# Two 32-blocks of a triangular inverse as one 64x64 block-diagonal product in a chunked RWKV-7 recurrence

### What is the reference?

```python
def step(state, inp):
    r_t, w_t, k_t, v_t, a_t, b_t = inp
    sa = jnp.einsum('bhvk,bhk->bhv', state, a_t)
    state = (state * w_t[:, :, None, :] + sa[..., None] * b_t[:, :, None, :]
             + v_t[..., None] * k_t[:, :, None, :])
    return state, jnp.einsum('bhvk,bhk->bhv', state, r_t)
```

### Which lines change?

The two 32x32 blocks of a matrix are handled in one product. The intermediate `X` becomes 64 columns wide and block-diagonal: ScalarE writes it in two copies, each scaled by a 0/1 column that clears the rows of the other block. The masks of the levels, and the tiles that are masked with them, become 64 columns wide as well. In the second batch `X` is now the stationary operand, and the product is added to the transposed inverse `TTs`; the other form, `Ts`, is then obtained by the transpose, where before the addition went to `Ts` and `TTs` was obtained by the transpose. To make room, `rhs` shares its memory with `PQ`, with one more wait, and the small constants move into another tile.

```diff
+    own = i % CH // 32 == j % CH // 32
+    for k in range(4):
+        t[:, CT["levels"] + k // 2] += np.where(own & (j // CH == k % 2), upper(2 << k), 0)
...
-        NTd, NTm = sb("NTd", (P, NB, CH)), sb("NTm", (P, NB, 3, B))
-        X, TTs, Ts, T64 = sb("X", (P, NB, B)), sb("TT", (P, NB, B)), sb("T", (P, NB, B)), sb("T64", (P, NB, CH))
-        rhs, PQ = sb("rhs", (P, NB, P)), sb("PQ", (P, NB, P))
+        NTd, NTm = sb("NTd", (P, NB, CH)), sb("NTm", (P, NB, 3, CH))
+        X, TTs, Ts, T64 = sb("X", (P, NB, CH)), sb("TT", (P, NB, B)), sb("T", (P, NB, B)), sb("T64", (P, NB, CH))
+        PQ = sb("PQ", (P, NB, P))
+        rhs = PQ
...
             def correction(t, k):
                 wait(act, t, "X", k + 1)
-                act.activation(flat(X[:]), BD[:, 0:2 * P], ACT.Copy).then_inc(s["Xe"], 1)
+                for h in range(2):
+                    act.activation(X[:, :, h * B:(h + 1) * B], BD[:, 0:2 * P].rearrange("p (b n) -> p b n", n=B), ACT.Copy,
+                                   scale=g.misc(5 + h)).then_inc(s["Xe"], 1)
...
+                wait(act, l, "HY")
                 natural(t, "an", rhs[:, :, 0:HD].rearrange("p (e j) n -> p j e n", e=2), q4(BB).rearrange("p j (e n) -> p j e n", e=2))
...
             def inverse(t, k):
                 wait(dve, t, "TX", k + 1)
-                wait(dve, t, "Te", k + 1)
-                dve.tensor_tensor(flat(Ts[:]), BD[:, 2 * P:4 * P], flat(Ts[:]), ALU.add).then_inc(s["Te"], 1)
-                wait(dve, t, "Te", k + 2)
-                dve.transpose(flat(TTs[:]), flat(Ts[:])).then_inc(s["TTe"], 1)
+                if k:
+                    wait(dve, t, "TTe", k)
+                dve.tensor_tensor(flat(TTs[:]), BD[:, 2 * P:4 * P], flat(TTs[:]), ALU.add).then_inc(s["TTe"], 1)
+                wait(dve, t, "TTe", k + 1)
+                dve.transpose(flat(Ts[:]), flat(TTs[:])).then_inc(s["Te"], 1)
...
-                dve.tensor_tensor(X[:], NTd[:, :, 0:B], over(level(0), NB), ALU.mult).then_inc(s["NTm"], 1)
+                dve.tensor_tensor(X[:], NTd[:], over(levels[:, 0, :], NB), ALU.mult).then_inc(s["NTm"], 1)
                 queries(l, 1)
-                dve.tensor_tensor(NTm[:], NTd[:, :, 0:B].unsqueeze(2).to_broadcast([P, NB, 3, B]), upper_levels, ALU.mult).then_inc(s["NTm"], 1)
+                dve.tensor_tensor(NTm[:], NTd[:].unsqueeze(2).to_broadcast([P, NB, 3, CH]), upper_levels, ALU.mult).then_inc(s["NTm"], 1)
...
                 for e, j, b in blocks:
-                    for q in quads:
-                        last = pe.matmul(BD[q, b * B:(b + 1) * B], NTm[q, b, k - 1, :] if k else X[q, b, :], Ts[q, b, :], start=True, stop=True)
+                    for rows in rows2:
+                        last = pe.matmul(BD[rows, b * B:(b + 1) * B], NTm[rows, b, k - 1, :] if k else X[rows, b, :], Ts[rows, b, :], start=True, stop=True)
                 last.then_inc(s["X"], 1)
 
             def corrected(t, k):
-                wait(pe, t, "Xe", k + 1)
+                wait(pe, t, "Xe", 2 * k + 2)
                 if k:
                     wait(pe, t, "TTe", k)
                 for e, j, b in blocks:
-                    for q in quads:
-                        last = pe.matmul(BD[q, (NB + b) * B:(NB + b + 1) * B], TTs[q, b, :], X[q, b, :], start=True, stop=True)
+                    for rows in rows2:
+                        last = pe.matmul(BD[rows, (NB + b) * B:(NB + b + 1) * B], X[rows, b, :], TTs[rows, b, :], start=True, stop=True)
                 last.then_inc(s["TX"], 1)
```

More of the change, by code:

```diff
@@ L43 @@
 PAIR_ROWS = ("w0", "a0", "kk", "ka", "rk", "gng", "gnb")
-CT = {n: i for i, n in enumerate(("ident", "causal", "small", "levels", "bones", "cent", "ahead", "misc"))}
+CT = {n: i for i, n in enumerate(("ident", "causal", "small", "levels", "levels2", "bones", "cent", "ahead"))}
+MISC = 64
 def constants():
@@ L57, in constants @@
     t[:, CT["small"]] = np.select([which == 0, which == 1], [upper(1), row == col], 0)
-    t[:, CT["levels"]] = np.select([which == k for k in range(4)], [upper(2 << k) for k in range(4)])
+    own = i % CH // 32 == j % CH // 32
+    for k in range(4):
+        t[:, CT["levels"] + k // 2] += np.where(own & (j // CH == k % 2), upper(2 << k), 0)
     t[:, CT["bones"]] = i // HD == j // HD
@@ L61, in constants @@
     t[:, CT["ahead"]] = j >= i
[L62 to L69, removed]
+    t[:, CT["small"], MISC + 0] = i[:, 0] < HD
+    t[:, CT["small"], MISC + 1] = i[:, 0] >= HD
+    t[:, CT["small"], MISC + 2] = ADALN_EPS
+    t[:, CT["small"], MISC + 3] = LN_EPS
+    t[:, CT["small"], MISC + 4] = GN_EPS
+    t[:, CT["small"], MISC + 5] = i[:, 0] % CH < CH // 2
+    t[:, CT["small"], MISC + 6] = i[:, 0] % CH >= CH // 2
+    t[:, CT["small"], MISC + 7] = i[:, 0] % 32 == 0
     reset = np.ones((P, HALF), np.float32)
@@ L905, in phase_recurrence @@
         BAB, BCD, HY = (BA, BB), (BC, BD), (HY0, HY1)
-        per_turn = {"M1e": 2, "NTd": 2, "NTm": 2, "PQa": NT, "M2e": 2, "TTm": 2, "T12e": 2, "ze": 2, "ge": 2, "ysb": 2, "PQ": 2, "TTe": 4, "Te": 5, "X": 4, "Xe": 4, "TX": 4,
+        per_turn = {"M1e": 2, "NTd": 2, "NTm": 2, "PQa": NT, "M2e": 2, "TTm": 2, "T12e": 2, "ze": 2, "ge": 2, "ysb": 2, "PQ": 2, "TTe": 4, "Te": 5, "X": 4, "Xe": 8, "TX": 4,
                     "ch": NC, "S": NC}
@@ L1153, in _ @@
             eye = small(1)
-            level = lambda k: g.tile("levels")[:, k * B:(k + 1) * B]
-            upper_levels = g.tile("levels")[:, B:4 * B].rearrange("p (k n) -> p k n", n=B).unsqueeze(1).to_broadcast([P, NB, 3, B])
+            levels = g.const[:, CT["levels"]:CT["levels"] + 2, :].rearrange("p a (k n) -> p (a k) n", n=CH)
+            upper_levels = levels[:, 1:4, :].unsqueeze(1).to_broadcast([P, NB, 3, CH])
             strict, incl = (g.tile("causal")[:, x * CH:(x + 1) * CH] for x in range(2))
@@ L1340, in turn @@
                 wait(dve, t, "X21")
-                dve.tensor_copy(flat(X[:]), BD[:, 0:2 * P]).then_inc(s["X21e"], 1)
+                dve.tensor_copy(X[:, :, 0:B], BD[:, 0:2 * P].rearrange("p (b n) -> p b n", n=B)).then_inc(s["X21e"], 1)
                 state(l, 7)
@@ L1409, in squares @@
                 for j in range(NT):
-                    last = pe.matmul(F[:, 2 * j:2 * j + 2], tmp[:, j * P:(j + 1) * P], g.const[:, CT["misc"], 0:2], start=True, stop=True)
+                    last = pe.matmul(F[:, 2 * j:2 * j + 2], tmp[:, j * P:(j + 1) * P], g.const[:, CT["small"], MISC:MISC + 2], start=True, stop=True)
                 last.then_inc(s["ss"], 1)
@@ L1458, in variance @@
                 for j in range(NT):
-                    last = pe.matmul(TL[:, 2 * j:2 * j + 2], ysb[l % 2][:, j * P:(j + 1) * P], g.const[:, CT["misc"], 0:2], start=True, stop=True)
+                    last = pe.matmul(TL[:, 2 * j:2 * j + 2], ysb[l % 2][:, j * P:(j + 1) * P], g.const[:, CT["small"], MISC:MISC + 2], start=True, stop=True)
                 last.then_inc(s["var"], 1)
@@ L1637, in turn @@
                     for q in (1, 3):
-                        last = pe.matmul(BC[quads[q - 1], b * B:(b + 1) * B], X[quads[q], b, :], TTs[quads[q], b, :], start=True, stop=True)
+                        last = pe.matmul(BC[quads[q - 1], b * B:(b + 1) * B], X[quads[q], b, 0:B], TTs[quads[q], b, :], start=True, stop=True)
                 last.then_inc(s["T12"], 1)
@@ L2316, in setup @@
     g.tile = lambda n: g.const[:, CT[n], :]
-    g.misc = lambda n: g.const[:, CT["misc"], n:n + 1]
+    g.misc = lambda n: g.const[:, CT["small"], MISC + n:MISC + n + 1]
     g.reset = sb("reset", [P, HALF])
```

### Where does the old version spend its time?

The page is one execution under the profiler, slowest core; times in us unless marked ns, Lnnn a source line. Parts: engine busy times, 40 slices in busy tenths (PEclk is TensorE's granted clock), DMA queues, the critical chain, the costliest instruction groups (busy, mean ns, idle before and its releaser), DMA issues. The chain is left out here.

```text
span 1831.8 us, 35801 instructions
## 1 busy us (share of the span) xinstructions
PE 1696.0 (93%) x15658; PEld 888.1 (48%) x15658; DVE 788.4 (43%) x1044; ACT 560.0 (31%) x873; POOL 454.4 (25%) x236
## 2 busy tenths in 40 slices
PE   5999678888889999889999999899999999999997
PEld 2444366766644455544444444444444444444443
DVE  5766555567422455611310168632323232332328
ACT  5212253455322455631221226431203021221210
POOL 1221122112021111212333302362325141423220
PEclk9999787899889999999999999999999999999999
DMA  9463000000102020041212031222111120202002
GB/s 356 145 195 126 12 4 4 4 4 4 50 24 70 24 58 1 1 138 35 57 46 57 0 115 35 92 93 69 35 59 47 49 84 19 81 24 92 0 1 92
DMA packets 105700, 109.94 MB, mean 60 GB/s; under 512 B 2508, under 2 KB 82522, under 8 KB 105306
## 3 DMA queue, kind: packets, MB, share of 16 engines
q1 hardware_dynamic: 105560, 107.82, 18.3%
HBM read 101.52 MB, written 4.19 MB: 58 GB/s over the span
## 5 line engine op out<-in xcount | busy, mean ns | idle before, releaser
L208 PE MATMUL tokens_ps<-a_hi,z 128*128 128x512 bf16 x960 | 248.9, 381 | 2.9 <-ACT ff_r L2167 2.8
L591 PE MATMUL ff_ps<-ff_hi,c_hi 128*128 128x512 bf16 x512 | 194.0, 379 | 0.9 <-DVE z L2271 0.9
L591 PE MATMUL ff_ps<-ff_lo,c_hi 128*128 128x512 bf16 x512 | 194.0, 379 | 0.0
L591 PE MATMUL ff_ps<-ff_hi,c_lo 128*128 128x512 bf16 x512 | 194.0, 379 | 0.0
L2271 DVE TENSOR_TENSOR z<-ff_ps,z 128x512 f32<-128x512 f32 x128 | 88.3, 690 | 204.6 <-PE ff_ps L591 204.2
L2167 ACT ACTIVATE ff_r<-tokens_ps,cols 128x1024 f32<-128x1024 f32 x32 | 35.6, 1114 | 436.6 <-PE tokens_ps L208 427.4
L208 PEld LDWEIGHTS tokens_ps<-a_hi,z 128*128 128x128 bf16 x960 | 94.0, 98 | 117.3 <-issue 5.3
L2094 POOL TENSOR_TENSOR z<-z 128x1024 bf16<-128x1024 f32 x28 | 62.2, 2221 | 352.8 <-ACT z L2090 352.8
L208 PE MATMUL tokens_ps<-a_lo,z 128*128 128x512 bf16 x480 | 143.2, 380 | 0.0
L2259 DVE TENSOR_TENSOR ff_r<-ff_r 128x1024 f32<-128x1024 f32 x32 | 41.1, 1285 | 226.9 <-ACT ff_r L2167 226.7
L185 POOL TENSOR_TENSOR mg_wlo<-mg_stage,mg_whi 128x1024 bf16<-128x1024 f32 x21 | 45.7, 2177 | 158.0 <-ACT mg_whi L181 158.0
(11 more groups left out here) (352 smaller groups left out, 3162.9 us busy)
## 6 DMA issues: line engine op xcount, KB each, us to landing
ada_w<-w_ada SPq DMA_DIRECT2D x8, 2048.0 KB, 8.1
ff_st<-w_ff SPq DMA_DIRECT2D x8, 2048.0 KB, 7.8
z<-w_ff SPq DMA_DIRECT2D x30, 512.0 KB, 4.1
mg_stage<-w_in SPq DMA_DIRECT2D x16, 512.0 KB, 4.1
zs_stage<-w_in SPq DMA_DIRECT2D x14, 512.0 KB, 6.9
z<-w_ada SPq DMA_DIRECT2D x6, 1024.0 KB, 13.5
z<-w_in SPq DMA_DIRECT2D x8, 512.0 KB, 4.9
z<-w_out SPq DMA_DIRECT2D x1, 4096.0 KB, 14.3
```

The costliest lines, as they stand in the source:

```text
L208: last = pe.matmul(out[:, h * HALF:(h + 1) * HALF], w[:, kt, :], a[:, slot, h * HALF:(h + 1) * HALF], start=(x == 0 and y == 0), stop=(x = ...
L591: last = pe.matmul(out, a[:, slot, at], w[:, x, n], start=(x == 0 and y == 0), stop=(x == k - 1 and y == 2))
```

### How fast was the old version?

| | us |
|---|---|
| median of 3 runs (1831.77 to 1836.45) | 1833.14 |
| the profiled execution's own time | 1833.6 |
| its span | 1831.8 |
| TensorE busy | 1696.0 |
| VectorE busy | 788.4 |
| ScalarE busy | 560.0 |
| GpSimd busy | 454.4 |

### Did it help?

The kernel now needs 0.63% more time.

| | us |
|---|---|
| before, median of 20 runs (1826.44 to 1844.98) | 1835.53 |
| after, median of 20 runs (1831.03 to 1863.00) | 1850.88 |
| ratio after / before | 1.0063, 95% interval 1.0041 to 1.0085 |
| profiled execution of after: own time, span | 1842.27, 1840.5 |
| TensorE busy, ScalarE busy in it | 1719.8, 574.8 |

The change made the kernel slower by 0.63%. The ratio leaves out three runs of after that were more than 1.5% above its fastest run; of the two medians it is 1.0084. The change did halve the instructions of the batches, but the new batches keep TensorE busy for longer. These are the groups of TensorE instructions of after between 150 and 720 us (busy us, mean ns of one | idle us just before, and what ended it); they answer to the four groups of the earlier trace rows.

What follows compares the result with a forecast made beforehand. The prediction took TensorE, running one fixed list of products in order, to set the pace in the recurrence's eight turns. Its terms, -1.3 - 0.4 + 0.5 + 0.2 = -1.0 us per turn, gave -8 us: 1825 us, range 1811 to 1838.

Steps and rivals of the forecast that it cites:

- the granted clock was taken as given: Eight turns of the recurrence: costs were taken from the profile of the kernel before, with no term for a clock change.
- The array term: TensorE's level batches: 32 larger instructions take about 0.77 us against 0.91, saving about 0.4 us per turn after larger weights.
- The stall term: TensorE's level batches: of 2.7 us per turn idle on issue, the first batch's stall stays, later ones go, saving 1.3 us.
- The chain terms: Between inverse levels: the transpose now on the path costs 0.5 us per turn, the extra ScalarE copy 0.2 us.
- a way to end slower by 13 us: Inverse levels: all transposes and copies exposed, 2.9 us per turn, against 1.3 us of stalls: 1846 us; chance of slower 0.20.
- the forecast of 1.0 us saved per turn: Each recurrence turn: stalls -1.3, array -0.4, transpose +0.5 and copy +0.2 sum to -1.0 us, -8 us in all.

### Why was the prediction wrong?

It forecast 1825 us, faster by 8 us, from four terms per turn: 1.3 us of stalls on issue saved, 0.4 us of array time saved, 0.5 us lost to the transpose that now stands ahead of the next level, 0.2 us lost to the second copy. The kernel became 0.63% slower (interval 0.41% to 0.85%).

**The step that failed: the granted clock was taken as given.** Every term was a duration at the clock of the kernel before, and a change of the clock had no term. With the 64x64 products, the recurrence runs at the lower level, 1.2 GHz, for longer. In the traces the first turn went from 29.2 us at a mean granted clock of 0.78 to 42.0 us at 0.50. With two levels, the time at the lower one is 2 x (1 - clock) x span: in the two profiled executions 132 us of 1831.8 before and 151 us of 1840.5 after. The runs say the same: 17 of the changed kernel average a clock of 0.955 and a span of 1845.0 us, 26 of the kernel before 0.965 and 1828.4 us, though these were measured on another occasion, on which the kernel before was some 4 us faster. The runs of the changed kernel alone go from 1829.2 us at 0.965 to 1855.5 us at 0.948. So at a clock of 0.965 the fastest run of the changed kernel is level with the mean of the kernel before.

**What shows it to be the main cause.** With each product of the changed kernel streaming 64 columns in place of 32, half of them useless, a batch took the same 1.07 to 1.12 us at the upper clock and a turn the same 32.4 us, but the mean clock rose to 0.979, the first turn fell to 31.3 us, and the kernel took 1813.7 us, 0.86% less than before (interval 0.58% to 1.13%). The longer batches and the longer chain were still there, so the lower clock accounts for the loss. That it also hides a gain is not shown. Useless products ahead of the recurrence, so that its first turn began at the upper clock, did not help (ratio to before 1.008, where the kernel before with the same products had 0.998): the clock fell again within that turn. The clock follows what the turn does, and not how it begins. The Trainium skill, TensorE: Matmul & The Clock Gate (Part 1), ties the upper level to sustained busy time. The rows differ here, since TensorE was busy for 34.45 of the 42.0 us of the changed kernel's first turn and the clock stayed at 0.50, and the measurement decides.

**The array term had the wrong sign.** A batch was put at 0.77 us, by the rate of 32x32 products that use two tiles. At the upper clock it went from 0.75 us (64 matrix instructions) to 1.07-1.12 us (32), at the lower from 1.07 to 1.86-1.92 us. The right row was in the trace of before: 32 matrix instructions of 64x64 on two tiles with 64 columns took 1.15 us. Going from 64 to 32 columns saves almost nothing. The Trainium skill, TensorEngine Tiling (Array Packing), Instruction Overhead, says that a product of one column takes as long as one of about 60. The trace agrees for 32 against 64 columns, with 1.07-1.12 us for a batch of either.

**The stall term was right in kind and too small.** In a turn at the upper clock, TensorE's stalls on issue were 4.1 us before and 0.7 or 1.2 us after, some 3 us less where 1.3 us was forecast. Only the later stalls were expected to go; over all turns, those in the first level fell too, from 8.1 to 4.4 us. The Trainium skill, Runtime: NRT & Kernel Launch (Instruction fetch mechanics), says that instructions arrive in blocks of 256. The trace of before agrees: in its turn at the upper clock, 127, 126 and 127 matrix instructions lie between one of the four stalls and the next, each with a weight load of its own, about 254 in all. That fewer and longer instructions wait less often fits this, but no run tests it.

**The chain terms were of about the right size.** The changed order of copies and transposes, run with the 32x32 products of before, cost 0.28% (0.05% to 0.52%), about 5 us, against 0.7 us x 8 = 5.6 us forecast. The interval is wide, and the granted clock of those runs was also lower, 0.963 against 0.965, so the waits alone are not measured. The forecast also named a way to end slower by 13 us, near the measured loss: all transposes and copies exposed, 2.9 us per turn. That it came near is luck, since the chain, with what it did to the clock, cost about 5 us, and more than half of the loss came only with the 64x64 products.

At the upper clock alone, the forecast of 1.0 us saved per turn looks close (33.59 to 32.41 us), but two terms were mis-sized and cancelled: TensorE was 1.7 us busier, where 0.4 us less was forecast, and 3.4 us of stalls were saved, 2.1 us more than forecast. Nor is the saving sure: these are two different turns, and in the two kernels with useless products ahead, where like turns can be compared at this clock, the changed one was 2.0 us shorter in the fourth turn and 0.8 us longer in the seventh.

What stays open: which property of the products the clock follows. Doubling the columns raised it, but the same run also took the blocks in another order, and no run varied either alone. With the 32x32 products and the changed chain the first turn had a clock of 0.57, against 0.78 before, so the chain may play a part as well; that is one trace of each.

### What carries over to other kernels?

Fewer, larger products on TensorE are not cheaper by their number: take the price of one from a row with the same stationary size, the same number of tiles at work and a column count near it (here 32 and 64 cost the same). When a change alters what TensorE does for long stretches, read the granted clock of those stretches in both traces before anything else, and compare like turns at the same level; here the first turn alone lost 12.8 us to the lower level, more than the 8 us that the whole change was forecast to save. Where a batch takes no longer with more columns, wider products are free at a given clock, and here they were better than free.

### What did the runs show of the hardware?

TensorE stayed at a granted clock of 0.50 for a whole turn of 42.0 us in which it was busy for 34.45 us. The same products with 64 columns each, at the same time per batch at the upper clock, were at 1.00 after the first batches. Matrix instructions of 64x64 on two tiles cost 1.07 to 1.12 us per 32 at the upper clock, whether 32 or 64 columns wide.
